# The last 64x64 transpose of a blockwise triangular inverse: from TensorE to VectorE, in a fused decoder layer

### Which function is being tuned?

```python
def hybrid_layer(x, ...):
    h = rms_norm(x, norm_gain)
    aq, ak, av, az, bqkv, bz, bbeta, balpha, gate_a, gate_b = jnp.split(h @ w_in, cuts, axis=-1)
    ya = moba_attention(to_heads(aq), to_heads(ak), to_heads(av)) * jax.nn.silu(az)
    ...
    o = gated_delta_rule(...)
    ...
    return x + merged @ w_out

def gated_delta_rule(q, k, v, g, beta):
    ...
    lower = jnp.where(strict, jnp.einsum('bhnid,bhnjd->bhnij', kb, k) * decay, 0.0)
    tmat = lax.linalg.triangular_solve(eye + lower, jnp.broadcast_to(eye, lower.shape),
                                       left_side=True, lower=True, unit_diagonal=True)
    u = tmat @ vb
    w = tmat @ (kb * jnp.exp(g)[..., None])
    ...
```

### What was edited?

The steps of level 2 move: its first product from slot 46 to 44, its second from 48 to 46, and the products behind it (`S_Y0` to `S_O`) two slots up as well. TensorE's transpose at slot 44 and VectorE's masking from PSUM are gone. VectorE instead runs, at slot 42 right behind the subtraction, the full transpose of level 0 and 1 (which is right for the squares on the diagonal), then overwrites the four off-diagonal 32x32 squares of the two 64x64 blocks, each a transpose that writes other partitions than it reads, and then masks.

```diff
 LEVELS = 3
+TURNS = LEVELS + 4
...
-S_Y, S_XY, S_XT = [36, 40, 46], [38, 42, 48], 44
-S_Y0, S_R1, S_Y1, S_O, S_YT = 51, 53, 55, 57, 61
+S_Y, S_XY = [36, 40, 44], [38, 42, 46]
+S_Y0, S_R1, S_Y1, S_O, S_YT = 49, 51, 53, 55, 61
...
-                if s == S_XT:
-                    pe.wait_ge(v_ready, (LEVELS + 1) * h + LEVELS)
-                    pe.transpose(B[:, 0:P], v[:, :], ident[:, :]).then_inc(vT_done, 1)
...
             def turned_part(n, h, first):
-
                 dve.wait_ge(v_ready, (LEVELS + 1) * h + n + 1)
                 if n or not first:
                     dve.wait_ge(xe_ready, LEVELS * h + n)
                 dve.transpose(vt[:, :], v[:, :]).then_inc(vt_ready, 1)
-                dve.wait_ge(vt_ready, (LEVELS - 1) * h + n + 1)
+                if n == LEVELS - 1:
+
+                    dve.wait_ge(vt_ready, TURNS * h + LEVELS)
+                    for a in range(0, P, 64):
+                        near, over = slice(a, a + 32), slice(a + 32, a + 64)
+                        dve.transpose(vt[over, near], v[near, over]).then_inc(vt_ready, 1)
+                        dve.transpose(vt[near, over], v[over, near]).then_inc(vt_ready, 1)
+                dve.wait_ge(vt_ready, TURNS * h + (n + 1 if n < LEVELS - 1 else TURNS))
                 if n:
                     dve.wait_ge(y_done, LEVELS * h + n)
                 dve.tensor_tensor(xe[:, :], vt[:, :], own[:, n, :], ALU.mult).then_inc(xe_ready, 1)
...
-                if s == S_XT:
-                    dve.wait_ge(vT_done, h + 1)
-                    dve.tensor_tensor(xe[:, :], B[:, 0:P], own[:, LEVELS - 1, :], ALU.mult).then_inc(xe_ready, 1)
                 if s in S_XY:
                     n = S_XY.index(s)
                     dve.wait_ge(xy_done, LEVELS * h + n + 1)
                     dve.tensor_tensor(v[:, :], v[:, :], B[:, P:2 * P], ALU.subtract).then_inc(v_ready, 1)
-                    if n + 1 < LEVELS - 1:
+                    if n + 1 < LEVELS:
                         turned_part(n + 1, h, first)
```

### Where does the old version spend its time?

How to read it: one execution, slowest core, us unless ns; L and a number is a source line. 1 busy time by engine, 2 the same in 40 slices (tenths; PEclk the granted TensorE clock), 3 DMA queues, 4 the chain that set the end, 5 groups by cost and what they waited for, 6 DMA issues and landing times.

```text
span 798.2 us, 12578 instructions
## 1 busy us (share of the span) xinstructions
PE 787.4 (99%) x3712; PEld 650.2 (81%) x3712; DVE 519.4 (65%) x1030; ACT 408.6 (51%) x625; POOL 103.3 (13%) x174
## 2 busy tenths in 40 slices
PE   8999999999999999999999999999999999999996
PEld 7878888888888888888888888888888888888884
DVE  5687558646855785487558647855784556765563
ACT  5755545545554645455455455554545654444450
POOL 7020201110101012010201110101012000001120
PEclk9999999999999999999999999999999999999998
DMA  9946655575656555746655565656555666578652
GB/s 248 261 126 182 173 160 172 153 201 157 184 158 164 167 168 160 196 144 183 183 159 163 162 189 144 184 158 188 154 178 160 186 198 191 173 252 273 202 165 106
DMA packets 179225, 142.16 MB, mean 178 GB/s; under 512 B 10897, under 2 KB 144257, under 8 KB 179073
## 3 DMA queue, kind: packets, MB, share of 16 engines
q1 hardware_dynamic: 179056, 141.59, 61.2%
q10 hardware_dynamic: 144, 0.26, 0.1%
HBM read 139.72 MB, written 2.10 MB: 178 GB/s over the span
## 4 chain that ended last, share of the span: by engine, by line
PE 95%; DVE 2%; issue 1%; DMA 1%; ACT 0%; SPq 0%; POOLq 0%; POOL 0%; DVEq 0%; ACTq 0%
PE pj L542 28%; PE pj L540 28%; PE pj L541 28%; PE dn_ps L592 1%; DVE w_lo L1082 1%; PE pj L828 1%; PE pj L827 1%; PE pj L826 1%; PE dn_ps L621 1%; PE dn_ps L616 1%; DMA w_raw<-in_w_in_dram 1%; PE dn_ps L579 1%; PE dn_ps L605 0%; DVE conv L1202 0%; PE mo_ps L651 0%
## 5 line engine op out<-in xcount | busy, mean ns | idle before, releaser
L1082 DVE TENSOR_TENSOR w_lo<-w_raw,w_hi 128x1024 fp32r<-128x1024 f32 x251 | 309.5, 1236 | 163.6 <-ACT w_hi L842 162.4
L540 PE MATMUL pj<-w_hi,xt_hi 128*128 128x512 f32 x860 | 350.0, 407 | 0.3 <-DVE w_lo L1082 0.3
L542 PE MATMUL pj<-w_hi,xt_lo 128*128 128x512 f32 x860 | 337.4, 392 | 0.0
L541 PE MATMUL pj<-w_lo,xt_hi 128*128 128x512 f32 x860 | 335.5, 390 | 0.0
L842 ACT ACTIVATE w_hi<-w_raw 128x1024 fp32r<-128x1024 f32 x251 | 263.0, 1056 | 109.6 <-PE pj L542 98.0
L542 PEld LDWEIGHTS pj<-w_hi,xt_lo 128*128 128x128 f32 x860 | 161.4, 188 | 35.4
L540 PEld LDWEIGHTS pj<-w_hi,xt_hi 128*128 128x128 f32 x860 | 161.9, 188 | 31.1 <-ACT gate L991 1.1
L541 PEld LDWEIGHTS pj<-w_lo,xt_hi 128*128 128x128 f32 x860 | 162.1, 188 | 30.1
L936 ACT ACTIVATE ysb<-dn_ps 128x128 f32<-128x128 f32 x24 | 6.7, 278 | 69.8 <-PE dn_ps L616 69.8
L475 POOL TENSOR_TENSOR xo<-v,own 128x128 f32<-128x128 f32 x24 | 18.4, 766 | 185.5 <-DVE v L1279 102.0
L1261 DVE SCALAR_TENSOR_TENSOR xs<-lrep,xs 128x15 f32<-128x15 f32 (+14 forms) x240 | 35.0, 220 | 0.0
(11 more groups left out here) (292 smaller groups left out, 753.2 us busy)
## 6 DMA issues: line engine op xcount, KB each, us to landing
w_raw<-in_w_in_dram SPq DMA_DIRECT2D x384, 256.0 KB, 3.1
w_raw<-in_w_out_dram SPq DMA_DIRECT2D x64, 256.0 KB, 3.8
w_raw<-in_w_branch_a_dram SPq DMA_DIRECT2D x32, 256.0 KB, 3.3
w_raw<-in_w_branch_b_dram SPq DMA_DIRECT2D x32, 256.0 KB, 3.5
gate<-in_x_dram SPq DMA_DIRECT2D x8, 256.0 KB, 5.2
gate<-in_x_dram SPq DMA_DIRECT2D x4, 512.0 KB, 7.6
gate<-in_final_norm_gain_dram SPq DMA_DIRECT2D x1, 1024.0 KB, 9.3
out_dram<-gate SPq DMA_DIRECT2D x4, 256.0 KB, 3.5
```

What stands on the lines that cost most here:

```text
L540: pe.matmul(bank[:, t, :], hi[:, k, tok], w_hi[:, slot, cs], start=(k == 0), stop=False)
L541: pe.matmul(bank[:, t, :], hi[:, k, tok], w_lo[:, slot, cs], start=False, stop=False)
L542: mm = pe.matmul(bank[:, t, :], lo[:, k, tok], w_hi[:, slot, cs], start=False, stop=(k == kt_all - 1))
L1082: dve.tensor_tensor(w_lo[:, slot, :], w_raw[:, slot, :], w_hi[:, slot, :].bitcast(F32), ALU.subtract).then_inc(lo_ready, 1)
```

### What were the times without the change?

| what | value |
|---|---|
| time, median of 3 (range) | 800.74 us (800.04 to 801.3) |
| profiled execution: its time, its span | 799.87 us, 798.2 us |
| busy share of TensorE, VectorE, ScalarE, GpSimd | 99%, 65%, 51%, 13% |
| chain that ended last, by engine | TensorE 95%, VectorE 2%, issue 1%, DMA 1% |
| TensorE's waits for others, all together | 3.0 us, the longest 1.6 us, at the start |
| starts of successive big matmuls (606.22, 606.45, 606.69, 606.91) | 0.23 us apart |
| weight load of the transpose at slot 44, last head | starts at 604.75, takes 0.14 us |
| small VectorE operations on 128x15 (`xs`), 240 of them | 35.0 us busy, 0.146 us each |

### What was expected?

The prediction took TensorE to bound the kernel: a new wait of 0.65 us a head less 0.11 us saved, over 8 heads, makes 4.3 us, so 805.0 us, range 802.6 to 807.4.

### What happened to the run time?

Change in run time: +0.78%.

The changed kernel takes 806.65 us (median of 6; 806.57 to 808.19) against 800.45 us before: ratio 1.0078, 95% interval 1.0065 to 1.0091, so 6.2 us slower.

A forecast was written before the change was run, and what follows sets the result against it.

The forecast's parts named there:

- TensorE bounds it and makes up nothing: Whole kernel: the chain of waits is 95% TensorE, so a new wait there, 0.65 us a head, is lost in full.
- Where the wait arises: VectorE, held by a split, starts v at slot 42 only 1.11 us before TensorE reaches slot 44, which then waits.
- The size of the wait: Slot 44: the product starts at about 1.75 instead of 1.11 us after v began; TensorE stands 0.65 us a head.
- the term for the four squares: VectorE, ahead of the mask: four small transposes, by 0.146 us each and one completion, take about 0.5 us.
- The rest of the chain: VectorE's v, transpose and mask, as at slot 38, start at 0, 0.33 and 0.67 and end at 0.98 us.
- The restart of TensorE behind the wait: Slot 44: the weight load, 0.23 us ahead of its matmul, is exposed; xe at about 1.5, product at about 1.75 us.
- The saving: TensorE, slots 44 to 48: dropping the transpose and moving the products saves net 0.11 us a head, 0.9 us in all.
- the exchange that was forecast: Slot 44: L616 (about 0.22 us) replaces the 0.11 us transpose; L621 replaces L616 at 46; slot 48 loses L621's 0.22 us.
- The sum: All heads: wait less saving, 8 x (0.65 - 0.11) = 4.3 us slower.
- The strongest other side: VectorE reaches slot 42 over 0.7 us earlier, no wait, about 799.8 us; no own chance given (faster 0.06, same 0.12).
- Its two reasons: Why VectorE might reach slot 42 over 0.7 us earlier: the four squares overlap, and the splits ahead of it shift.

### Why was the prediction right in its sign and too small in its size?

**The main cause.** The change makes TensorE stand 0.93 us in every head, at slot 44, where it needs the transposed and masked part of `v` that VectorE has begun only 1.1 us earlier. With the same instructions, but with one of VectorE's weight splits moved behind that chain, the wait is gone and the kernel takes 799.12 instead of 806.65 us; the heads are then 74.24 instead of 75.17 us apart. 8 x 0.93 = 7.4 us is that difference of 7.5 us.

**TensorE bounds it and makes up nothing: right.** Before, TensorE's waits were 3.0 us in all, at the start for the most part. The new waits come 8 times, and the distance of the heads grows by 0.76 us, which over 8 heads is 6.1 of the measured 6.2 us.

**Where the wait arises: right.** The forecast was that VectorE comes to slot 42 late, since a weight split holds it. In the changed kernel VectorE idles 4.44 us, in program order, until ScalarE has made the upper part of the weights for that split; `v` starts at 611.30, right behind the split and a reciprocal. With the split moved behind it, `v` waits 0.22 us for TensorE's product and for nothing else. On the page before this is invisible: there VectorE is busy 65% of the span.

**The size of the wait: too small.** The step that failed is the term for the four squares, put at about 0.5 us by 0.146 us for a small VectorE operation. Measured, four squares of 0.20 us each start every 0.23 us and take 0.94 us. The 0.146 us was a misreading: it is the busy time of the substitution's steps divided by their number (35.0 us / 240), and these steps overlap. The page of the kernel before has the mean time of one in the same line, 220 ns, and its timeline of VectorE, last head, has ten of them in 1.51 us, which puts their starts (1.51 - 0.22) / 9 = 0.14 us apart:

```profile
L1261 DVE SCALAR_TENSOR_TENSOR xs<-lrep,xs 128x15 f32<-128x15 f32 (+14 forms) x240 | 35.0, 220 | 0.0
```

```profile
583.42 1.51 DVE L1261 SCALAR_TENSOR_TENSOR xs<-lrep,xs 128x15 f32<-128x15 f32 x10
```

So a square lasts no longer than a step of the substitution; what the term took for granted is that squares overlap as those steps do, and they do not. Four times the 220 ns of that line would have given 0.88 us. The term was low even by its own figure, as four times 0.146 us is 0.58 us. Why the steps overlap and the squares do not stays open.

The 0.44 us that the squares were short of were partly made up, by luck, by two other terms. The rest of the chain was put at 0.98 us and took 0.94 us. The restart of TensorE behind the wait was put at about 0.25 us after `xe`, but it cost 0.16 us (the next product starts at 613.56, so this one, at 0.22 us each, in effect at 613.34, less 613.18). So the wait was put at 0.65 us and measured 0.93 us.

**The length that was free.** Without the four squares (and without the part of the inverse that they carry), at the same slots, the kernel takes 799.29 us: the chain then lasts 0.95 us from the start of `v`, and the product follows the last big matmul by the normal 0.23 us. All that the squares add to that chain is thus stall: 0.94 us of squares, 0.93 us of stall.

**The saving: right at the old slots, somewhat larger at the new ones.** It was put at 0.11 us a head. With the transposes on VectorE and the products at their old slots the heads are 74.31 us apart, 0.10 us less than before, and the kernel takes 799.48 us. With the wait lifted at the new slots they are 74.24 to 74.26 us apart, 0.15 to 0.17 us less. About 0.12 us of this is the exchange that was forecast: 0.11 us more at slot 44, where the big matmuls around the small work are 1.04 instead of 0.93 us apart, and 0.23 us less at slot 48, which has lost its product. Of each kernel only one execution was profiled, and 0.03 to 0.05 us a head stay unplaced.

**The sum.** Forecast 8 x (0.65 - 0.11) = 4.3 us, measured 8 x (0.93 - 0.17) = 6.1 us. The time lay in the upper part of the range. The strongest other side was 799.8 us, if VectorE came to slot 42 over 0.7 us earlier as the squares overlap and the splits shift. Its condition and its price hold: with the one split moved, `v` starts 2.89 instead of 1.11 us ahead of slot 44, and the kernel takes 799.12 us. Its two reasons did not come about: the squares did not overlap, and the split did not shift until the program moved it.

The Trainium skill, VectorE: DVE Perf Modes, in the section on the trn2 errata, says that VectorE operations that read SBUF pay a fixed cost per instruction, so that many small tiles pay it each time. The trace agrees: a 32x32 square takes 0.20 us and the 128x128 transpose, with four times the elements in each partition, 0.31 us. The same section of the Trainium skill gives a table row of 58 cycles plus the elements of a row, at 0.96 GHz, which would make a square (58 + 32) / 0.96 = 94 ns (an estimate by that page), and a fixed term of about 150 cycles, measured on a copy, which would make it (150 + 32) / 0.96 = 190 ns (an estimate too); the 199 to 206 ns of the trace lie near the second.

### What carries over to other kernels?

When work moves from the engine that bounds the kernel to one with idle time, ask at which moment the result is needed and when the chain to it can begin, not how busy the receiving engine is: here 35% idle time did not help, as the engine stood in program order before a wait. Measure the free length at that place (0.95 us here) and hold the new chain against it. Price an instruction by the distance between starts of its own kind where a row has it, and by the time that one lasts where none has: busy time divided by the number is less than either where instructions overlap (0.146 us here, for steps of 0.22 us). If the chain is too long, an independent operation ahead of the chain is the first thing to move behind it. Leaving the products at their old slots would have done nearly as well (799.48 against 799.12 us), since the same transposes cost nothing there.

### What was not expected of the hardware?

Three of GpSimd's operations in each head, the third `xo` and both `xf`, got three times faster, though their instructions are the same: the third `xo` went from 1.37 to 0.46 us, the two `xf` from 1.37 and 1.44 to 0.46 us. The third `xo` before and after, in the timelines of GpSimd, last head:

```profile
604.21 1.37 POOL L475 TENSOR_TENSOR xo<-v,own 128x128 f32<-128x128 f32 x1 [7.29 <-DVE v L1279]
```

```profile
611.65 0.46 POOL L476 TENSOR_TENSOR xo<-v,own 128x128 f32<-128x128 f32 x1 [7.29 <-DVE v L1280]
```

Before, VectorE made a `w_lo` from 604.05 to 605.27 beside it, an operation with two inputs in SBUF; after, it ran transposes, with one. The `xf`, which moved two slots up with the last `v`, no longer have a `w_lo` beside them. GpSimd's busy time on the page fell from 103.3 to 80.6 us. The Trainium skill, SBUF — State Buffer, in the section on the two sides of SBUF, says that VectorE and GpSimd share a pair of ports, and that of a VectorE operation with two SBUF inputs and a GpSimd operation that reads SBUF the one that starts first has the pair for its whole length. The durations agree with that, as far as spans on GpSimd, which are rough, can show it: `w_lo` started 0.16 us ahead of `xo`, and `xo` ended 0.31 us behind it. It did not enter the time: no wait of TensorE for `xo` stands in either trace, and with the products back at their old slots the two `xf`, again beside a `w_lo`, took 1.38 and 1.44 us while the kernel took 799.48 us.

A second one: the four squares did not overlap, though the program has no wait between them. They start 0.23 us apart at a duration of 0.20 us, while the `w_lo` behind the mask starts 0.21 us after the mask, which lasts 0.29 us, and the steps of the substitution, 0.22 us long, start 0.14 us apart.
